# Sums split in the time steps' job, and output turned and stored inside the last stream

### What is the reference?

```python
# mixer: 32 heads of 64, state 128, causal over 512 tokens
dt  = softplus(x @ w_dt + dt_bias)              # 32 heads x 512 tokens
cum = cumsum(dt * a, tokens)                    # a < 0, one for each head
decay[h, i, j] = exp(cum[h, i] - cum[h, j]) if j <= i else 0
y[h] = (decay[h] * (C @ B.T)) @ (dt * x)[h]     # and D * x
# the end of the second block
def second_block(x, ...):
    for l in range(DEPTH):
        x = x + g1 * _mixer(...)
        x = x + g2 * _conv_ffn(...)
    return _rmsnorm(x, final_g)                 # 512 x 1024, f32
```

### What was edited?

`Steps` now also splits the running sums into their three parts and writes `picks`, `ident` and `mask`, in five more pieces of VectorE's work behind the scan, and gives TensorE 20 filler products (128 x 128 by 128 x 128) at the end of its job. In `state_space` the transposes of `dt` and `cum` go to other banks, the first two spreads stand right behind them, and ScalarE's exponentials of head 0 stand ahead of those of the weights. Some buffers move. The stage `finish` is gone: a closing part `Out` of the last stream transposes feature tile by feature tile, ScalarE copies each, and issues a store for every two tiles (128 partitions x 4 x 256 elements, where a store had 128 x 1024).

```diff
-        tail = [(plan["od_x"], mixed, *h), (plan["od_dt"], Steps(k, dt, tmp, cum), *h),
+        tail = [(plan["od_x"], mixed, *h), (plan["od_dt"], Steps(k, dt, tmp, cum, odd_spread(k), at_tile(43), at_tile(59)), *h),
...
-    def __init__(self, k, dt, tmp, cum, after=None, flush=None):
-        self.k, self.after, self.flush = k, after, flush
+
+    def __init__(self, k, dt, tmp, cum, spread, rest_at, rounded_at, after=None, flush=None):
+        self.k, self.after, self.flush, self.spread_with = k, after, flush, spread
         self.dt, self.tmp, self.cum = (v[0:SSM_H, :] for v in (dt, tmp, cum))
+        self.low, self.rounded = k.view(rest_at, S)[0:SSM_H, :], k.split_view(rounded_at, S)[0:SSM_H, :]
+
+    def tensor_end(self, pe):
+        self.k.keep_busy(pe, self.stream.first_chunk(self.job) % 2 * 4 + 1, 20)
...
-        dve.tensor_tensor_scan(cum, cum, tmp, 0.0, ALU.mult, ALU.add)
+        link(dve.tensor_tensor_scan(cum, cum, tmp, 0.0, ALU.mult, ALU.add))
+        yield
+        mask, parts, ident, picks = self.spread_with
+        low, rounded = self.low, self.rounded
+        link(dve.tensor_scalar(parts[0:32, :], cum, 1.0, None, ALU.mult))
+        link(dve.tensor_tensor(low, cum, parts[0:32, :], ALU.subtract))
+        yield
+        link(dve.tensor_scalar(rounded, low, 1.0, None, ALU.mult))
+        dve.tensor_scalar(parts[32:64, :], low, 1.0, None, ALU.mult)
+        yield
+        link(dve.tensor_tensor(low, low, rounded, ALU.subtract))
+        dve.tensor_scalar(parts[64:96, :], low, 1.0, None, ALU.mult)
+        yield
+        for i in range(3):
+            dve.tensor_scalar(picks[i * 32:i * 32 + 32, :], k.ident[0:SSM_H, 0:SSM_H], 1.0, None, ALU.mult)
+        dve.tensor_scalar(ident, k.ident, 1.0, None, ALU.mult)
+        dve.tensor_scalar(mask, k.upper.unsqueeze(1).to_broadcast([P, ST, P]), 1.0, -NEG, ALU.subtract, ALU.mult)
         yield
...
+def odd_spread(k):
+
+    return (k.split_view(at_tile(41), ST, P), k.split_view(at_tile(40), S), k.split_view(at_tile(42), P),
+            k.split_view(at_tile(42) + P, SSM_H))
...
-    xw, state = k.view(W(39), 3, S), k.view(W(42), 3, S)
-    faded, mid = k.view(W(45), S), k.view(W(46), S)
+    xw, state = k.view(W(50), 3, S), k.view(W(43), 3, S)
+    faded, mid = k.view(W(46), S), k.view(W(39), S)
     between = k.view(W(47), 3, S)
-    mask, parts = k.split_view(W(50), ST, P), k.split_view(W(51), S)
-    low = k.view(W(52), S)
-    ident = k.split_view(W(53), P)
-    picks = k.split_view(W(53) + P, SSM_H)
+    mask, parts, ident, picks = odd_spread(k)
     small = k.view(W(54), 3, P)
     dt_tok, cum_tok, end = (small[:, i, :] for i in range(3))
     weights = k.view(W(55), 8 * SSM_H)
     to_end, since, fade = weights[:, 0:96], weights[:, 96:192], weights[:, 192:256]
-    rounded = k.split_view(W(56), S)
     AUX = (5, 6, 7)
 
     with k.stage() as st:
-        (step, prepared, bowed, scanned, ended, laid, x_turned, x_taken, b_turned, b_taken, cb_made, cb_taken, weighed, grown, stated,
-         passed, mixed_in, scaled, spread, decayed, masked, mixed, finished, bent) = st.signals(24)
+        (step, prepared, bowed, scanned, ended, x_turned, x_taken, b_turned, b_taken, cb_made, cb_taken, weighed, grown, stated,
+         passed, mixed_in, scaled, spread, decayed, masked, mixed, finished, bent) = st.signals(23)
 
         turns_of, kinds = {}, {"X": (x_turned, x_taken), "B": (b_turned, b_taken), "CB": (cb_made, cb_taken), "ST": (grown, stated),
                                "IN": (mixed_in, scaled)}
@@ -3742,17 +3765,16 @@
 
             for i, src in enumerate((dt, cum)):
                 for t in range(ST):
-                    m = pe.transpose(PS[:, i, t * SSM_H:(t + 1) * SSM_H], src[0:SSM_H, t * P:(t + 1) * P],
+                    m = pe.transpose(PS[:, 3 + i, t * SSM_H:(t + 1) * SSM_H], src[0:SSM_H, t * P:(t + 1) * P],
                                      k.ident[0:SSM_H, 0:SSM_H])
                 m.then_inc(scanned, 1)
+            spread_sums(0)
+            spread_sums(1)
             for piece in turns_of[-1]:
                 aux(*piece)
                 if piece[3] == 0:
                     pe.wait_ge(prepared, 1)
                     pe.matmul(PS[:, 2, 0:P], ends, small[:, 1, :], start=True, stop=True).then_inc(ended, 1)
-            pe.wait_ge(laid, 1)
-            spread_sums(0)
-            spread_sums(1)
             for n in range(NH):
                 if n + 2 < NH:
                     spread_sums(n + 2)
@@ -3792,11 +3814,12 @@
                     ins = act.activation(dec[n % 4][:, at], PS[:, n % 2, at], ACT.Exp, bias=cum_tok[:, t * SSM_H + n:t * SSM_H + n + 1])
                 ins.then_inc(decayed, 1)
 
+            act.wait_ge(prepared, 1)
+            decays(0)
             act.wait_ge(prepared, 2)
             act.activation(weights, weights, ACT.Exp).then_inc(bowed, 1)
             for piece in turns_of[-1]:
                 aux(*piece)
-            decays(0)
             decays(1)
             for n in range(NH):
                 if n + 2 < NH:
@@ -3864,9 +3887,9 @@
 
             dve.tensor_copy(ends, k.ident[:, P - 1:P].to_broadcast([P, P]))
             dve.wait_ge(scanned, 1)
-            dve.tensor_copy(dt_tok, PS[:, 0, 0:P]).then_inc(step, 1)
+            dve.tensor_copy(dt_tok, PS[:, 3, 0:P]).then_inc(step, 1)
             dve.wait_ge(scanned, 2)
-            dve.tensor_scalar(cum_tok, PS[:, 1, 0:P], -1.0, None, ALU.mult).then_inc(prepared, 1)
+            dve.tensor_scalar(cum_tok, PS[:, 4, 0:P], -1.0, None, ALU.mult).then_inc(prepared, 1)
             dve.wait_ge(step, 1)
             link.n = 1
             first = turns_of[-1]
@@ -3877,17 +3900,6 @@
             dve.tensor_tensor(to_end, cum_tok[:, 0:96], end[:, 0:96], ALU.subtract)
             dve.tensor_tensor(since, end[:, 0:96], cum_tok[:, 32:128], ALU.subtract)
             dve.tensor_tensor(fade, end[:, 0:64], end[:, 32:96], ALU.subtract).then_inc(prepared, 1)
-            link(dve.tensor_scalar(parts[0:32, :], cum[0:32, :], 1.0, None, ALU.mult))
-            link(dve.tensor_tensor(low[0:32, :], cum[0:32, :], parts[0:32, :], ALU.subtract))
-            link(dve.tensor_scalar(rounded[0:32, :], low[0:32, :], 1.0, None, ALU.mult))
-            dve.tensor_scalar(parts[32:64, :], low[0:32, :], 1.0, None, ALU.mult)
-            link(dve.tensor_tensor(low[0:32, :], low[0:32, :], rounded[0:32, :], ALU.subtract))
-            dve.tensor_scalar(parts[64:96, :], low[0:32, :], 1.0, None, ALU.mult)
-            for i in range(3):
-                dve.tensor_scalar(picks[i * 32:i * 32 + 32, :], k.ident[0:SSM_H, 0:SSM_H], 1.0, None, ALU.mult)
-            dve.tensor_scalar(ident, k.ident, 1.0, None, ALU.mult)
-            dve.tensor_scalar(mask, k.upper.unsqueeze(1).to_broadcast([P, ST, P]), 1.0, -NEG, ALU.subtract,
-                              ALU.mult).then_inc(laid, 1)
             aux(*first[3])
             mask_head(0)
             for n in range(NH):
@@ -3968,7 +3980,7 @@
     return plan[f"tok{l}"], take, rms.hi, rms.lo
 
 
-def second(k, plan, l):
+def second(k, plan, l, out):
     h = split_tiles(k, A_WORK, A_H)
     take = Region(k, A_WORK + DT * S)
     T = take(ST, N_TOK)
@@ -4008,9 +4020,10 @@
     else:
         rms_next = x_norm(k, lambda t: col(k, "final_g_2", t), None, dst=k.H)
         tail = []
+    jobs = conv_jobs(k, plan, l, rms, lambda t: mod_col(k, l, 5, t), rms_next)
+    closing = [] if l == 0 else [Out(k, rms_next, jobs[-1][1], k.H, k.view(A_WORK, ST, D), out)]
     Stream(k, [(plan[f"ba{l}"], branch_a, *oT[0]), (plan[f"bb{l}"], branches, *oT[1]),
-               (plan[f"wout{l}"], add, branches.hi, branches.lo),
-               *conv_jobs(k, plan, l, rms, lambda t: mod_col(k, l, 5, t), rms_next), *tail], HALVES_AT).run()
+               (plan[f"wout{l}"], add, branches.hi, branches.lo), *jobs, *tail], HALVES_AT, closing=closing).run()
 
 
 class IndexScores:
@@ -4210,42 +4223,55 @@
         even(k, plan)
         odd(k, plan)
         for l in range(2):
-            second(k, plan, l)
-        finish(k, out)
-
-
-def finish(k, out):
-
-    nc, PS = k.nc, k.PS
-    src = k.H
-    y = k.view(A_WORK, ST, D)
-    with k.stage() as st:
-        turned, taken, stored = st.signals(3)
-
-        @st.block.tensor
-        def _(pe):
-            n = 0
+            second(k, plan, l, out)
+
+
+class Out:
+
+
+    def __init__(self, k, rms, add, src, y, out):
+        self.k, self.rms, self.add, self.src, self.y = k, rms, add, src, y
+        self.out = out[0].rearrange("(t p) n -> p t n", p=P)
+
+    def signals(self, st):
+        self.turned, self.taken, self.stored = st.signals(3)
+
+    def more(self, block):
+        pass
+
+    def begin_pool(self, pool):
+        pass
+
+    def pool(self, pool):
+        pass
+
+    def bank(self, f):
+
+        return self.k.PS[:, (self.add.stream.first_chunk(self.add.job) + 1) % 2 * 4 + f % 3, :]
+
+    def tensor(self, pe):
+        for f in range(DT):
+            pe.wait_ge(self.rms.scaled, f + 1)
```

(39 more changed lines are left out.)

### What did one profiled run look like?

The page is one execution under the profiler, slowest core; times in us unless marked ns, Lnnn a source line. Parts: engine busy times, 40 slices in busy tenths (PEclk is TensorE's granted clock), DMA queues, the critical chain, the costliest instruction groups (busy, mean ns, idle before and its releaser), DMA issues. The chain is left out here.

```text
span 3715.2 us, 48033 instructions
## 1 busy us (share of the span) xinstructions
PE 3606.1 (97%) x18583; PEld 2993.6 (81%) x18583; DVE 1790.0 (48%) x3386; ACT 1484.3 (40%) x3007; POOL 1429.8 (38%) x1295
## 2 busy tenths in 40 slices
PE   7998999999999999999999999999999999999999
PEld 6878977888878678788888877788888877788887
DVE  3657656453545645436353275444343275444343
ACT  3562234322344444343233245534344245534342
POOL 2221034445434234524544432245554432245553
PEclk9999999999999999999999999999999999999999
DMA  3210012454322022225443321023322321023321
GB/s 105 76 52 1 1 57 80 137 181 147 136 92 91 1 69 80 90 82 188 163 153 108 100 69 35 24 80 102 96 92 85 100 69 35 24 80 102 94 93 51
DMA packets 231293, 317.78 MB, mean 86 GB/s; under 512 B 9909, under 2 KB 147100, under 8 KB 231068
## 3 DMA queue, kind: packets, MB, share of 16 engines
q1 hardware_dynamic: 202390, 263.26, 22.1%
q10 hardware_dynamic: 28678, 51.46, 4.1%
HBM read 312.59 MB, written 2.10 MB: 85 GB/s over the span
## 5 line engine op out<-in xcount | busy, mean ns | idle before, releaser
L330 PE MATMUL banks<-split,split 128*128 128x512 f32 (+2 forms) x11760 | 2687.4, 389 | 20.2 <-ACT split L349 9.2
L330 PEld LDWEIGHTS banks<-split,split 128*128 128x128 f32 x11760 | 2184.3, 188 | 495.6 <-ACT split L349 17.9
L353 POOL TENSOR_TENSOR split<-kept,split 128x512 fp32r<-128x512 f32 (+2 forms) x1162 | 1353.7, 1169 | 1845.0 <-ACT split L349 1843.0
L349 ACT ACTIVATE split<-kept 128x512 fp32r<-128x512 f32 (+2 forms) x1162 | 648.7, 564 | 1554.4 <-PE banks L330 1510.3
L1475 DVE SCALAR_TENSOR_TENSOR work<-banks,kept,work 128x511 f32<-128x511 f32 (+1 forms) x176 | 120.5, 746 | 257.0 <-ACT work L1457 256.2
L810 DVE SCALAR_TENSOR_TENSOR work<-work,kept 128x512 f32<-128x512 f32 x168 | 195.5, 1164 | 6.0
L757 DVE TENSOR_TENSOR kept<-banks,kept 128x512 f32<-128x512 f32 x64 | 40.6, 685 | 264.0 <-PE banks L330 264.0
L759 DVE SCALAR_TENSOR_TENSOR kept<-banks,kept 128x512 f32<-128x512 f32 x48 | 33.3, 745 | 252.5 <-PE banks L330 252.5
L1060 PE MATMUL banks<-work 128*128 128x128 f32 x928 | 136.2, 276 | 0.1
L3146 PE MATMUL banks<-work 128*128 128x128 f32 x1088 | 127.7, 276 | 3.2 <-DVE work L3437 3.2
L506 DVE COPY work<-banks 128x512 f32<-128x512 f32 (+1 forms) x64 | 37.4, 643 | 189.4 <-PE banks L330 189.4
(11 more groups left out here) (388 smaller groups left out, 3176.3 us busy)
## 6 DMA issues: line engine op xcount, KB each, us to landing
work<-in_mod_w ACTq DMA_DIRECT2D x48, 1024.0 KB, 5.9
kept<-in_ffn_w SPq DMA_DIRECT2D x94, 512.0 KB, 4.8
kept<-in_w_up SPq DMA_DIRECT2D x88, 512.0 KB, 4.8
kept<-in_w_in SPq DMA_DIRECT2D x36, 1024.0 KB, 5.0
kept<-in_od_w_in SPq DMA_DIRECT2D x20, 1024.0 KB, 5.1
kept<-in_ffn_w SPq DMA_DIRECT2D x18, 1024.0 KB, 5.2
kept<-in_w_down SPq DMA_DIRECT2D x18, 1024.0 KB, 5.1
kept<-in_ev_w_in SPq DMA_DIRECT2D x8, 1024.0 KB, 5.2
```

The lines of the kernel that those rows point to most:

```text
L330: m = pe.matmul(self.bank(q, j), lhs, rhs, start=t == 0 and i == 0, stop=t == job.KT - 1 and i == 2)
L349: act.activation(self.weights(s, 0), self.source(s), ACT.Copy).then_inc(self.rounded, 1)
L353: pool.tensor_tensor(self.weights(s, 1), self.source(s), self.weights(s, 0), ALU.subtract).then_inc(self.k.slices_split, 1)
```

### How long did it take before?

| what | before |
|---|---|
| median of 3 runs | 3715.75 us |
| profiled execution, own time | 3716.98 us |
| its span | 3715.2 us |
| TensorE busy | 3606.1 us (97%) |
| VectorE busy | 1790.0 us (48%) |
| ScalarE busy | 1484.3 us (40%) |
| GpSimd busy | 1429.8 us (38%) |
| mean granted clock of TensorE | 0.993 |

### What was expected?

TensorE, busy 97% of the span, was taken to bound the kernel. State space 8.5 us less, fillers 2.3 more and end 3.5 less gave 9.7 us less, so 3706.0 us, range 3701.5 to 3711.0.

### Did it help?

The kernel needs nearly the same time, 0.16% less.

| what | before | changed |
|---|---|---|
| median of 17 runs each | 3716.56 us | 3711.0 us |
| ratio, 95% interval | | 0.9984 (0.9977 to 0.9990) |
| lowest run | 3714.2 us | 3706.56 us |
| highest run of the changed kernel | | 3715.99 us |
| profiled execution, own time | 3716.98 us | 3715.23 us |

The ratio is 5.9 us less, from 3.7 to 8.5. One of the 17 runs of the kernel before took 4540.41 us; it counts as slow and stays out of the ratio, which is made of fast runs alone.

A forecast was written before the change was run, and what follows sets the result against it.

The forecast's parts named there:

- The state space: Start of the state space: no 6.07 us wait for the mask and most half-clock time gone, 8.5 us less.
- The first masked head: Start of the state space: first head some 5.5 us earlier, waiting for the weights' exponentials, perhaps 1.7 us later.
- A further 3 us: Start of the state space: most of the half-clock stretch gone, some 3 us more gained.
- VectorE's extra work beside the projection: Convolution stretch: VectorE has room beside a projection chunk, so its 6.5 us of moved work cost nothing.
- The fillers: Convolution stretch: 20 filler products on busy TensorE fill no gap and cost 2.3 us at full clock.
- The end: End of the kernel: transposes turned tile by tile hide under the last scaling, 3.5 us less.
- The way to be slower: Half clock stays, fillers cost 4.6 us, short stores take back the gains: 3718 us; slower by over 0.2% given 0.02.

### Why the time fell by less than forecast

The forecast was 3706.0 us, 9.7 us less than before, in a range of 3701.5 to 3711.0; measured were 3711.0 us and 5.9 us less by the ratio. The direction was right, and so was where the time is won and lost; the price of the fillers was half of its true size, and the time came out at the very edge of the range. With the fillers at 4.5 us the forecast's own sum is 8.5 - 4.5 + 3.5 = 7.5 us less, 3708.2 us.

**The main cause.** The kernel is faster because TensorE no longer waits 6 us at the start of the state space for constants that VectorE now makes beside the projection: from the first transpose to the third head's products it takes 15.2 us in place of 23.5. The output, turned and stored under the last scaling, gives another 3.8 us. It is only 5.9 us faster because 20 filler products take 4.5 us of TensorE's time in a stretch where TensorE has no gap. Without them the kernel takes 0.9966 of the time before, 12.6 us less.

**The state space: forecast 8.5 us less, measured 8.3.** The first masked head was to come 5.5 us earlier and comes 5.1 us earlier. It waits, as forecast, for ScalarE, whose exponentials of the weights were to come 1.7 us later, behind the spreads and one head's exponentials, and start 6.5 us after the first transpose where they started 4.1, so 2.4 later. A further 3 us were put down to the clock, with most of the half-clock stretch gone. The stretch did shrink, from about 10 us to about 3.4. But the size of the sum was right and its account was not, which is luck: with the idle time filled by products and nothing else changed, the stretch shrank as much, the third head came only 1.9 us earlier, and the kernel's time could not be told from before (0.9997, interval 0.9988 to 1.0005). So holding the clock is worth 1.9 us by itself, and the other 6.4 came only with the constants and spreads earlier. How these 6.4 split between the 5.1 us of the first head and the products moved ahead of it was not measured by itself.

**VectorE's extra work beside the projection: forecast no cost, and none was seen.** From a fixed point in the time steps' job to the state space the time grew by 4.5 us with the fillers, and by 0.7 us without them and with VectorE's work in place; those 0.7 us go with a wait of 1.03 us for GpSimd, which comes ahead of that work and so is not caused by it.

**The fillers: forecast 2.3 us, measured 4.5.** This step missed, and it is the largest miss. The row of 80 records in 9.09 us was read as 80 products. An f32 product of this shape leaves two records in the trace; the code at that place asks for 40. So one costs 0.227 us, and 20 cost 4.5. That they fill no gap was right: taken away they gave 3.8 us in the trace (6.7 us by the ratios, where the interval of the run without them reaches 5 us to either side), and doubled they cost 4.3 us more in it, beside 0.9 us more at the start of the state space. That they run partly at half clock (6.25 us for 20) does not make them dearer, since the real products behind them run at full clock then: the stretch at half clock around the job lasts about 7 us with 0, 20 and 40 fillers.

**The end: forecast 3.5 us less, measured 3.8.** By itself, in the kernel before, the new tail gave 4.5 us by the ratio (0.9979 to 0.9997) and 3.7 in the trace. The stores in shorter pieces landed 3.0 to 3.6 us after their issue, where the old ones took 2.7 to 2.9. ScalarE, with the issue of the stores, is now what sets the pace: a pair of copies and a store take it 1.56 us, while VectorE scales two tiles in 1.34.

**The sum.** With the fillers at their true size it is 4.5 - 8.3 - 3.8 = -7.6 us, which lies in the measured interval (3.7 to 8.5 us less). What is left between 7.6 and 5.9 is not attributed to a step: it is less than the uncertainty, and single executions of the same changed kernel differ by more, by stretches at half clock far from the change. In one profile two stood at 2264 and 3105 us, in a second profile neither, and one at 2241 instead.

**The way to be slower** named in the forecast, fillers at 4.6 us and the clock staying at half, did not come true. Its 4.6 us for the fillers are near the measured 4.5 by luck: it doubled, for the half clock, a price that was half of the true one. The stretch at half clock at the start of the state space shrank, and the short stores took back at most some tenths of a us.

### What carries over to other kernels?

Before pricing a product by a row of the trace, divide the row's count by what the code asks for: the number of records is not the number of products. Beside a stream that already keeps TensorE busy, filler products cost their whole length, even where the clock is at half; inside a wait of 6 us they cost nothing here, and what they gave could not be seen in the kernel's time. An idle gap is worth closing by moving the work it waits for: filling it to hold the clock gave 1.9 us where moving the work gave 8.3.

### What did the runs show of the hardware?

The granted clock of TensorE is at half in different places of different executions of the same program. The changed kernel's two profiles differ in three such places behind the state space, and by 3.8 us between the last product of its heads and the last scaling. Over the eight profiles, whose TensorE has the same work there, that stretch took 2380.2 to 2387.3 us. Over its 28 runs, those with a mean clock of 0.994 took 3709.4 to 3709.6 us on average on the two occasions, and those with 0.992 took 3714.7 to 3715.1. The Trainium skill, TensorE: Matmul & The Clock Gate, section "What's actually happening", says of a kernel's start that the number of products that the same kernel runs at the low clock varies from run to run; these two profiles show the like in the middle of a kernel. Spans of single profiles of such a kernel can so differ by some 7 us with the same work. Between two near marks they mostly agreed to some 0.2 us (from the nine records to the first transpose 112.7 to 112.9 us in three profiles with 20 fillers), but not always: with 40 fillers the same code at the start of the state space took 0.9 us more.

A product of 128 x 128 by 128 x 128 in f32 took 0.227 us at full clock and left two records (40 products, 80 records, 9.09 us). The Trainium skill, FP8 and Floating Point Precision, section "TensorE Precision Notes", says that true FP32 takes four passes through the array. By an estimate from that page, four passes of 128 columns are as long as one of 512; the projection's products of 512 columns behind the doubled fillers took 13.62 / 59 = 0.231 us each at full clock, and the trace has 0.227 for the f32 product.

In the gap filled with products the clock still fell, at 1224 to 1227 us (0.58), behind three microseconds in which TensorE was busy for 1.86. So a gap that is filled can be followed by a fall in the next thin place.
